# One fixed expert in place of two in a mixture of 16: five token-wide and eleven gathered experts a layer, with all gathers ahead of the second expert

## The chip, the core and the metric

The kernel runs on one core of one Trainium2 chip. The metric is the time of one execution on the device, in microseconds (us). The engines are TensorE (PE, matrix products), VectorE (DVE), ScalarE (ACT), GpSimd (POOL) and SyncE (SP, which issues nearly all loads of weights). A product lands in one of eight PSUM banks; everything else lives in SBUF.

## The reference, cut to what matters

The program has two blocks of two layers each, on 256 tokens of width 1024. The second block runs, in each layer, a mixer, a layer norm, a mixture of 16 experts and another layer norm. The change concerns the mixture (MoE) alone:

```python
def hierarchical_moe(x, w_grp, b_grp, w_rt, b_rt, w_gate, w_up, w_down):
    p_grp = jax.nn.softmax((x @ w_grp + b_grp).astype(jnp.float32), axis=-1)
    g = jnp.argmax(p_grp, axis=-1)
    ...
    top_val, top_idx = lax.top_k(logits, TOPK_IN_GROUP)
    w_e = jax.nn.softmax(top_val, axis=-1) * w_g[..., None]
    expert_id = g[..., None] * EXPERTS_PER_GROUP + top_idx
    combine = jnp.sum(jax.nn.one_hot(expert_id, N_EXPERTS, dtype=jnp.float32) * w_e[..., None], axis=2)

    def per_sequence(args):
        xs, cs = args
        h = jax.nn.silu(jnp.einsum('sd,edf->sef', xs, w_gate)) * jnp.einsum('sd,edf->sef', xs, w_up)
        return jnp.einsum('sef,efd->sd', h * cs[..., None].astype(h.dtype), w_down)
```

There are four groups of four experts. Each token picks one group, and two experts inside it; an expert's hidden width is 256.

## The kernel before

**Number form.** Each float32 operand of a product is kept as a high and a low part, and a product is three matmuls: high by high, low by high, high by low. A chunk of weights (1 MB, 128 partitions x 2048) lands in one of three buffers of `ring`. ACT casts its high part (L1722), DVE subtracts it for the low part (L1869), both into one of three split buffers: slots 0 and 1 are the halves of `wH` and `wL`, slot 2 is `XHL`, which holds the parts of X until all tokens are gathered. `next_split` takes the least recently used of the slots that it is allowed (`slots`), and the cast then waits for the end of that slot's previous user (`split_prev`).

**Loading.** SP goes through the list of chunks in the order in which PE will use them, and issues chunk n (L1225) when chunk n-3 is split. Of an expert that is known only at run time it first waits for `ids_ready` and loads the expert's number (L1209).

**Experts.** In a layer, 16 places are run in the order of `SEQ`. "S" is a fixed expert and "D" one of four experts of the group that has more than 128 tokens (or of a default); both are *dense*: all 256 tokens go through. "A", "B" and "C" are three other lists of experts; their tokens, at most 128 of each list, are first *gathered* by matmuls with a one-hot `selR` (16 of `gathers`, L918, copied out of the banks by ACT as `gH` and `gL`, L1342). A dense expert has gate and up (96 matmuls 128x256, L458) and down (24 of 128x512, L1067). A gathered one has 24 of 128x512 (L1010), two transposes and 12 of 128x512 (L1048); after the last expert of a list its outputs are scattered back (L1089). Each expert needs three chunks: f1 (gate, or the first half of gate and up), f2 (up, or the second half) and dn (down). PE runs f1 and f2 of place i, then the down of place i-1, and so on.

**Order by hand.** Each engine has its own written order of `moe(l)`, and waits on the others by semaphores. At the start PE runs S0's gate and up with the router's logits inside, then `ranks`, then S1's gate and up with the first four gathers inside, and the other twelve in S0's down. Places are named below by list and number (A1 is the second expert of A), ids are the run-time experts' numbers, and `hsR` is the split hidden of a gathered expert.

```python
SEQ = [("S", 0), ("S", 1), ("D", 0), ("A", 0), ("A", 1), ("A", 2), ("D", 1), ("A", 3), ("B", 0), ("B", 1), ("D", 2),
       ("B", 2), ("B", 3), ("C", 0), ("C", 1), ("D", 3)]
```

Of the kernel before, what the change touches and what calls it, by code (L numbers as in the profile page):

```python
# [51 lines left out]
def build(nc, io, out_dram, stop=None):  # L52
    x_d, mem_d = io["x"], io["mem"]
    DEPTH, D = io["norm_pre"].shape
    S = x_d.shape[1]
# [15 lines left out]
    with ctx:  # L71
# [205 lines left out]
        def own(signal):  # L277

            made[signal.name] = made.get(signal.name, 0) + 1
            return made[signal.name]  # L280
# [90 lines left out]
        def out_key(i):  # L371
# [14 lines left out]
                  "y_high", "first_done", "scattered"))  # L386


        SEQ = [("S", 0), ("S", 1), ("D", 0), ("A", 0), ("A", 1), ("A", 2), ("D", 1), ("A", 3), ("B", 0), ("B", 1), ("D", 2),
               ("B", 2), ("B", 3), ("C", 0), ("C", 1), ("D", 3)]  # L390
        FIRST = dict(D=0, A=GE, B=2 * GE, C=3 * GE, S=N_EXP - 2)
        place_of = lambda i: FIRST[SEQ[i][0]] + SEQ[i][1]
        dense = lambda i: SEQ[i][0] in "SD"
        nth_dense = {i: sum(dense(a) for a in range(i)) for i in range(N_EXP) if dense(i)}
# [11 lines left out]
        def _(eng):  # L406
# [466 lines left out]
            def moe(l):  # L873
# [34 lines left out]
                def gathers(lo, hi):  # L908

                    if lo == 0:  # L910
                        eng.wait_ge(sel_ready, nth(pe, sel_ready))
                        for _ in range(T):
                            eng.wait_ge(xl_ready, nth(pe, xl_ready))
                    for j in range(lo, hi):
                        k, a = j // 2, j % 2
                        ps = open_bank(eng, ("gx", l, j))
                        for t in range(T):
                            last = mm(ps[:, 0:SLOTS], XHL[:, a, t * D + k * P:t * D + (k + 1) * P], selR[:, t, :],  # L918
                                      start=t == 0, stop=t == T - 1)
                        last.then_inc(*fills(("gx", l, j)))  # L920
                    if hi == 2 * KT:
                        slot_user[2] = ("gx", l, hi - 1)

                def combine():

                    eng.wait_ge(combine_ready, nth(pe, combine_ready))
                    ps = open_bank(eng, ("ct", l))
                    for t in range(T):
                        last = nc.tensor.transpose(ps[0:N_EXP, t * P:(t + 1) * P], comb[:, t, :], ident)
                    last.then_inc(*fills(("ct", l)))  # L930

                def weights(pair):

                    if pair == 0:
                        eng.wait_ge(com_split, nth(pe, com_split))
                    ps = open_bank(eng, ("cb", l, "moe", pair))
                    for a in range(2):
                        c = place_of(dense_at[2 * pair + a])
                        row = permR[:, c:c + 1].to_broadcast([N_EXP, P])
                        mm(ps[:, a * S:(a + 1) * S], row, comR[:, 0, :], start=True, stop=False)  # L940
                        last = mm(ps[:, a * S:(a + 1) * S], row, comR[:, 1, :], start=False, stop=True)
                    last.then_inc(*fills(("cb", l, "moe", pair)))
# [25 lines left out]
                            last = nc.tensor.transpose(ps[:, j * P:(j + 1) * P], selR[:, t, q * P:(q + 1) * P].bitcast(F32), ident)  # L968
                        last.then_inc(*fills(("st", l, b)))

                three = lambda i, part: (0, 1, 2) if i > 2 or (i, part) == (2, 1) else (0, 1)

                def whose(i):

# [52 lines left out]
                def down_weights(i, end):  # L1027

                    tiles_ = next_split(eng, [(0, None, ("moe_w_down_2", l, whose(i), 0, CT))], end, CW,
                                        (0, 1, 2) if i else (0, 1), by_scalar("dn", i))  # L1030
                    noted("dn", i)
                    assert i < N_EXP - 2 or split_slot[-1] < 2
                    return tuple(a.rearrange("p (k n) -> p k n", k=CT) for a in tiles_)
# [59 lines left out]
                    elif (t, half) == (T - 1, 1):  # L1093
                        last.then_inc(scattered, 1)

                def first_gathers():

                    combine()
                    gathers(0, 4)

                front(0, logits, None, (counts,))
                ranks()
                front(1, None, first_gathers)
                weights(0)
                gathers(4, 10)
                down(0, lambda: gathers(10, 16))

                def placed_weights():

# [207 lines left out]
        def _(eng):  # L1317
# [20 lines left out]
            def copy_out(key, dst, width=512, scale=1.0, part=P):  # L1338

                eng.wait_ge(*filled_at(key))  # L1340
                ps = banks[items[key][0]]
                act(dst, ps[0:part, 0:width], ACT.Copy, scale=scale).then_inc(*empties(key))  # L1342
# [361 lines left out]
            def moe(l):  # L1704
# [29 lines left out]
                def gathered(lo, hi):  # L1734

                    for j in range(lo, hi):
                        copy_out(("gx", l, j), (gH, gL)[j % 2][:, j // 2, :], SLOTS)

                def pair_weights(pair):

                    copy_out(("cb", l, "moe", pair), cbt[:, 2 * pair:2 * pair + 2, :].rearrange("p e n -> p (e n)"))

                gate_of(0)
                high("f1", 1)
                eng.wait_ge(rt_arg, nth(ac, rt_arg))
                act(rt[:, 96:104], rt[:, 96:104], ACT.Exp).then_inc(rt_exp, 1)
                eng.wait_ge(rt_exp, own(rt_exp))
                high("f2", 1)
                eng.wait_ge(rt_arg2, nth(ac, rt_arg2))
                act(rt[:, 106:108], rt[:, 106:108], ACT.Exp).then_inc(rt_exp2, 1)  # L1750
                eng.wait_ge(rt_exp2, own(rt_exp2))
                high("dn", 0)
                gate_of(1)
                copy_out(("ct", l), comT, S, part=N_EXP)
                gathered(0, 4)
                pair_weights(0)
                gathered(4, 10)
                high("f1", 2)
                gathered(10, 16)
                high("f2", 2)  # L1760
                pair_weights(1)
                pair_weights(2)
# [82 lines left out]
        def _(eng):  # L1845
# [654 lines left out]
            def moe(l):  # L2500
# [59 lines left out]
                for b in range(N_GRP):  # L2560
# [2 lines left out]
                        stt(ptab_now, ptab[:, b, :], o_b, ptab_now, ALU.mult, ALU.add)  # L2563
                    ins.then_inc(ve_done, 1)
                    eng.wait_ge(ve_done, own(ve_done))
                v.tensor_copy(ids[:, 0:N_EXP - 2], ptab_now[0:1, N_EXP:2 * N_EXP - 2]).then_inc(ids_ready, 1)
                eng.wait_ge(ids_ready, own(ids_ready))
                v.tensor_copy(permR[:, :], ptab_now[:, 0:N_EXP]).then_inc(ve_done, 1)
                eng.wait_ge(ve_done, own(ve_done))
# [6 lines left out]
                for q, (scale, base) in enumerate(((over[:, 1:2], 1), (over_at[:, 1:2], 2), (over[:, 0:1], 0))):  # L2576
                    done = ve_done if q < 2 else mask_ready
                    stt(gmask[:, :, q:q + 1], gdiff[:, :, q:q + 1], scale, go[:, :, base:base + 1], ALU.mult, ALU.add).then_inc(done, 1)
                    eng.wait_ge(done, own(done))
                split("f1", 1)  # L2580
                eng.wait_ge(*filled_at(("rk", l)))
                v.tensor_copy(rank[:, :, :], banks[items[("rk", l)][0]][:, 0:8].rearrange("p (t q) -> p t q", t=T))\
                    .then_inc(*empties(("rk", l)))
# [4 lines left out]
                    for t in range(T):  # L2588
                        ins = ts(selR[:, t, q * P:(q + 1) * P], iota, rank[:, t, q:q + 1], gmask[:, t, q:q + 1], ALU.is_equal, ALU.mult)
                ins.then_inc(sel_ready, 1)  # L2590
                split("f2", 1)

                def gate_part(i):

# [17 lines left out]
                first_max(EM, red(2), k16, o2, N_EXP)  # L2612
                tt(rt[:, 106:108], red(2), red(1), ALU.subtract).then_inc(rt_arg2, 1)
                eng.wait_ge(rt_arg2, own(rt_arg2))
                eng.wait_ge(rt_exp, nth(ve, rt_exp))
                v.tensor_reduce(red(3), gd, AX_X, ALU.add).then_inc(ve_done, 1)
                eng.wait_ge(ve_done, own(ve_done))
# [54 lines left out]
                def y_low(q):  # L2672

                    for half in range(2):
# [2 lines left out]
                        tt(yR[:, 1, c], banks[items[("y", l, q, half)][0]][:, :], yR[:, 0, c], ALU.subtract)\  # L2677
                            .then_inc(*empties(("y", l, q, half)))

                split("dn", 0)  # L2680
                gate_part(1)
                eng.wait_ge(*emptied_at(("ct", l)))
                split_tile(comR[:, 0, :], comR[:, 1, :], comT, com_split)
                weighed(0)
                up_part(1)
                split("f1", 2)
# [57 lines left out]
def shape_constants(HD, T, S, N_BUCKETS, CMP_BLOCK, CMP_STRIDE, N_EXP):  # L2744
    p = np.arange(P)[:, None]
    c = np.arange(P)[None, :]
    t, q = np.arange(T)[None, :, None], np.arange(S)[None, None, :]
    early = [p == c, (p // HD == c // HD) / HD]
    early += [p // (1 << i) == c // (1 << i) for i in range(7)]
    early += [np.where(p >= c, 0.0, NEG)]  # L2750
    turn = np.where((c == p - 32) & (c % HD < 32), -1.0, 0.0) + ((c == p + 32) & (c % HD >= 32))
    n = np.arange(16)[None, None, :]
    later = np.where(P * t + p[:, :, None] < q, 0.0, NEG)
    table = np.zeros((P, 4, 32))
    for b, experts in enumerate(([2, 3, 14, 15, 4, 5, 6, 7, 8, 9, 10, 11, 12, 13], [4, 5, 6, 7, 8, 9, 10, 11, 12, 13, 14, 15, 2, 3],
                                 [8, 9, 10, 11, 4, 5, 6, 7, 12, 13, 14, 15, 2, 3], [12, 13, 14, 15, 4, 5, 6, 7, 8, 9, 10, 11, 2, 3])):
        for at, e in enumerate(experts + [0, 1]):
            table[e, b, at] = 1.0
        table[:, b, N_EXP:N_EXP + len(experts)] = experts
    late = [turn, p >= c, later[:, 0], later[:, 1, P:], table]  # L2760
    late += [np.where(P * t + p[:, :, None] >= CMP_STRIDE * n + CMP_BLOCK - 1, 0.0, NEG)]
    late += [np.float32(ROPE_THETA) ** (-(p % (HD // 2)).astype(np.float32) / np.float32(HD // 2))]
    late += [np.broadcast_to(N_EXP - np.arange(N_EXP), (P, N_EXP))]
    rel = np.zeros((N_BUCKETS + 1, 2 * S))
    rel[N_BUCKETS] = NEG
    for b, lo, hi in t5_segments(N_BUCKETS, P):
        rel[b, lo + S - 1:hi + S - 1] = 1.0
        rel[N_BUCKETS, lo + S - 1:hi + S - 1] = 0.0
    flat = lambda parts: np.concatenate([np.asarray(a, np.float32).reshape(P, -1) for a in parts], 1)
    return flat(early), flat(late), rel.astype(np.float32)  # L2770
# [49 lines left out]
```

## Time and profile before

| | us |
|---|---|
| median of 3 runs | 1428.42 |
| lowest and highest run | 1426.92, 1430.79 |
| profiled execution | 1424.81 |
| its span in the trace | 1422.7 |
| granted TensorE clock, mean | 0.991 |

The span counts from the first to the last traced instruction of the profiled execution; its own time is 2.1 us longer. The numbers of the rows are microseconds from the start of the span. The second block's layer 0 has its MoE from about 832 to 1050, layer 1 from about 1195 to 1416. In the MoE of layer 0 the gates of the places start at: D0 875.72, A0 896.48, A1 907.55, A2 915.99, D1 926.12, A3 940.70, B0 951.73, B1 960.20, D2 970.56, B2 985.55, B3 996.59, C0 1005.05, C1 1015.73, D3 1026.48.

### The profile page before, as it was taken

The numbers are of one execution on the slowest core, as the hardware profiler recorded it, in microseconds if no ns is written. First come the engines' busy times: TensorE is split into PE (matmuls) and PEld (weight loads), VectorE is DVE, ScalarE is ACT, GpSimd is POOL, SyncE is SP. The second block draws the span as 40 slices with busy tenths as digits, with TensorE's granted clock in tenths as the row PEclk, the third lists the DMA queues.
The fourth block names the chain that finished last, engine by engine and source line by source line (L and its number), as shares of the span: only waits on it lengthen the run. The fifth ranks groups of instructions, "written<-read, shape, count | busy, mean of one in ns | idle before, by whom it ended". The sixth has DMA issues, their size and how long they took to land.

```text
span 1422.7 us, 22648 instructions
## 1 busy us (share of the span) xinstructions
PE 1348.6 (95%) x9134; PEld 1207.2 (85%) x9134; DVE 1096.2 (77%) x1432; ACT 606.0 (43%) x877; POOL 61.3 (4%) x70
## 2 busy tenths in 40 slices
PE   7999999998999999999999989999989988999997
PEld 6999889997998988997997779888779767888876
DVE  7788797577887898667878895777876688667786
ACT  4534432335243332333216445555631463455664
POOL 1110100003000000000200020000000002000000
PEclk9999999999999999999999999999999999999999
DMA  8535744534544533543652134888855405468882
GB/s 264 175 119 177 252 140 157 169 128 133 178 149 152 204 132 129 191 171 93 201 191 76 60 123 144 276 282 275 295 169 182 148 18 161 142 214 280 282 280 105
DMA packets 194999, 249.65 MB, mean 175 GB/s; under 512 B 5786, under 2 KB 168858, under 8 KB 194896
## 3 DMA queue, kind: packets, MB, share of 16 engines
q1 hardware_dynamic: 189136, 227.66, 48.5%
q0 software_dynamic: 5072, 18.73, 3.7%
q8 instruction: 73, 1.20, 0.3%
q10 hardware_dynamic: 688, 1.82, 0.3%
q14 instruction: 30, 0.25, 0.0%
HBM read 246.09 MB, written 2.10 MB: 174 GB/s over the span
## 4 chain that ended last, share of the span: by engine, by line
PE 63%; DVE 21%; ACT 6%; DMA 6%; issue 3%; POOL 1%; SPq 0%; DVEq 0%; ACTq 0%; POOLq 0%
PE bank L458 34%; PE bank L482 7%; DVE wL L1869 7%; PE bank L676 4%; PE bank L1067 4%; PE bank L1010 3%; ACT wH L1722 2%; DMA ring<-in_moe_w_down 2%; DVE wH L1867 2%; DMA ring<-in_w_in 1%; PE bank L1048 1%; DVE proj L2039 1%; DMA ring<-in_moe_w_up 1%; PE bank L508 1%; PE bank L556 1%
## 5 line engine op out<-in xcount | busy, mean ns | idle before, releaser
L1869 DVE TENSOR_TENSOR wL<-ring,wH 128x2048 fp32r<-128x2048 f32 x181 | 419.2, 2316 | 92.6 <-ACT wH L1722 73.4
L458 PE MATMUL bank<-hH,wH 128*128 128x256 f32 x1648 | 477.4, 290 | 12.6 <-DVE wL L1869 12.5
L458 PE MATMUL bank<-hL,wH 128*128 128x256 f32 x1648 | 466.1, 283 | 0.0
L458 PE MATMUL bank<-hH,wL 128*128 128x256 f32 x1648 | 466.0, 283 | 0.0
L458 PEld LDWEIGHTS bank<-hH,wH 128*128 128x128 f32 x1648 | 315.7, 192 | 23.6 <-DVE wL L1869 18.4
L458 PEld LDWEIGHTS bank<-hL,wH 128*128 128x128 f32 x1648 | 315.8, 192 | 1.1 <-issue 0.2
L458 PEld LDWEIGHTS bank<-hH,wL 128*128 128x128 f32 x1648 | 315.7, 192 | 0.0
L1722 ACT ACTIVATE wH<-ring 128x2048 fp32r<-128x2048 f32 x65 | 124.7, 1918 | 74.2 <-PE bank L1067 17.5
L1867 DVE CAST wH<-ring 128x2048 fp32r<-128x2048 f32 x68 | 83.5, 1228 | 33.4 <-PE bank L458 16.0
L1447 ACT ACTIVATE big<-bank 128x512 f32<-128x512 f32 x40 | 23.9, 597 | 148.3 <-PE bank L458 148.2
L1869 DVE TENSOR_TENSOR XHL<-ring,XHL 128x2048 fp32r<-128x2048 f32 x28 | 64.1, 2289 | 12.5 <-ACT XHL L1722 12.1
L482 PE MATMUL bank<-wH,hH 128*128 128x512 f32 x176 | 69.9, 397 | 0.1
L482 PE MATMUL bank<-wL,hH 128*128 128x512 f32 x176 | 68.6, 390 | 0.0
L482 PE MATMUL bank<-wH,hL 128*128 128x512 f32 x176 | 68.5, 389 | 0.0
L1722 ACT ACTIVATE XHL<-ring 128x2048 fp32r<-128x2048 f32 x28 | 53.8, 1922 | 30.8 <-PE bank L458 15.9
L1067 PE MATMUL bank<-wH,hidR 128*128 128x512 f32 x192 | 63.7, 398 | 2.5 <-DVE L L2605 2.4
L2233 DVE SCALAR_TENSOR_TENSOR L<-big,bank 128x512 f32<-128x512 f32 x32 | 22.0, 688 | 51.4 <-PE bank L676 51.2
L2039 DVE SCALAR_TENSOR_TENSOR proj<-convs,PC,proj 128x256 f32<-128x256 f32 x120 | 58.2, 485 | 4.3
L1048 PE MATMUL bank<-wH,hsR 128*128 128x512 f32 x160 | 53.0, 392 | 0.7 <-DVE hsR L2669 0.7
L1432 ACT ACTIVATE wH<-ring 128x2048 fp32r<-128x2048 f32 x20 | 38.2, 1912 | 32.7 <-PE bank L458 17.3
L1010 PE MATMUL bank<-XHL,gH 128*128 128x512 f32 x160 | 50.8, 399 | 0.1
L458 PE MATMUL bank<-hH,XHL 128*128 128x256 f32 x256 | 48.1, 284 | 2.3 <-DVE hsR L2669 2.3
(451 smaller groups left out, 2214.0 us busy)
## 6 DMA issues: line engine op xcount, KB each, us to landing
ring<-in_w_gate SPq DMA_DIRECT2D x40, 1024.0 KB, 5.0
ring<-in_w_in SPq DMA_DIRECT2D x34, 1024.0 KB, 5.4
ring<-in_moe_w_down SPq DMA_DIRECT2D x32, 1024.0 KB, 5.1
ring<-in_moe_w_gate SPq DMA_DIRECT2D x40, 512.0 KB, 3.9
ring<-in_moe_w_up SPq DMA_DIRECT2D x40, 512.0 KB, 4.9
ring<-in_moe_w_gate SPq DMA_DIRECT2D x12, 1024.0 KB, 5.4
ring<-in_moe_w_up SPq DMA_DIRECT2D x12, 1024.0 KB, 5.9
ring<-in_sb_w_in SPq DMA_DIRECT2D x12, 1024.0 KB, 5.0
```

What stands on the lines that cost most here:

```text
L458: last = mm(ps[:, m * CW:m * CW + (width if token_major else S)], a, b, start=k == 0 and i == 0, stop=k == KT - 1 and i == 2)
L482: last = mm(ps[t][:, :], a[:, kk, t * P:(t + 1) * P], b[:, k, :], start=kk == 0 and i == 0, stop=kk == KT - 1 and i == 2)
L676: last = mm(ps[:, m * S:(m + 1) * S], wb[:, k, (2 * j + m) * P:(2 * j + m + 1) * P], YT[:, n, k, :], start=k == 0, stop=k == CT - 1)
L1010: last = mm(ps[:, :], h[:, kk, q * P:(q + 1) * P], w[:, k, :], start=kk == 0 and n == 0, stop=kk == KT - 1 and n == 2)
L1048: last = mm(acc[key][:, :], hsR[:, nth_sparse[i] % 2, a, k * P:(k + 1) * P], w[:, k, half * 512:(half + 1) * 512], start=i == first_of[q] ...
L1067: last = mm(acc[key][:, :], hidR[:, nth_dense[i] % 2, a, k * S + t * P:k * S + (t + 1) * P], w[:, k, half * 512:(half + 1) * 512], start=i ...
L1432: act(split_tiles(split_slot[n])[0], ring[:, splits[n] % RING, :], ACT.Copy).then_inc(act_high, 1)
L1447: act(gates[:, n % GSLOTS, :], ps[:, :], ACT.Tanh, scale=0.5).then_inc(*empties(("gate", l, g)))
L1722: act(split_tiles(split_slot[n])[0], ring[:, splits[n] % RING, :], ACT.Copy).then_inc(act_high, 1)
L1867: v.tensor_copy(high, raw_w).then_inc(ve_done, 1)
L1869: tt(low, raw_w, high, ALU.subtract).then_inc(split_ready, 1)
L2039: ins = stt(c, u, w, c, ALU.mult, ALU.add)
```

## The change

The second fixed expert goes; eleven experts are gathered in place of ten, and five are dense in place of six. The order of places is new, the table that deals out the experts has a place more, and one id more is looked up. On PE all 16 gathers stand behind `ranks` and ahead of the second expert. ACT and DVE follow: the second expert's casts and low parts move behind router steps and copies of gathered tokens. The slots that a chunk may use change from the third place on. In all PE has 258 instructions fewer.

```diff
-        SEQ = [("S", 0), ("S", 1), ("D", 0), ("A", 0), ("A", 1), ("A", 2), ("D", 1), ("A", 3), ("B", 0), ("B", 1), ("D", 2),
-               ("B", 2), ("B", 3), ("C", 0), ("C", 1), ("D", 3)]
-        FIRST = dict(D=0, A=GE, B=2 * GE, C=3 * GE, S=N_EXP - 2)
+        SEQ = [("S", 0), ("D", 0), ("D", 1), ("A", 0), ("A", 1), ("A", 2), ("A", 3), ("B", 0), ("D", 2), ("B", 1), ("B", 2),
+               ("B", 3), ("C", 0), ("C", 1), ("C", 2), ("D", 3)]
+        FIRST = dict(D=0, A=GE, B=2 * GE, C=3 * GE, S=N_EXP - 1)
...
-                three = lambda i, part: (0, 1, 2) if i > 2 or (i, part) == (2, 1) else (0, 1)
+                three = lambda i, part: (0, 1, 2) if i >= 2 else (0, 1)
...
                     tiles_ = next_split(eng, [(0, None, ("moe_w_down_2", l, whose(i), 0, CT))], end, CW,
-                                        (0, 1, 2) if i else (0, 1), by_scalar("dn", i))
+                                        (0, 1, 2) if i < N_EXP - 2 else (0, 1), by_scalar("dn", i))
...
-                def first_gathers():
-
-                    combine()
-                    gathers(0, 4)
-
                 front(0, logits, None, (counts,))
                 ranks()
-                front(1, None, first_gathers)
-                weights(0)
-                gathers(4, 10)
-                down(0, lambda: gathers(10, 16))
+                gathers(0, 2 * KT)
+                front(1, combine, lambda: weights(0))
+                down(0)
...
                 gate_of(0)
-                high("f1", 1)
                 eng.wait_ge(rt_arg, nth(ac, rt_arg))
                 act(rt[:, 96:104], rt[:, 96:104], ACT.Exp).then_inc(rt_exp, 1)
                 eng.wait_ge(rt_exp, own(rt_exp))
-                high("f2", 1)
+                high("f1", 1)
+                gathered(0, 8)
                 eng.wait_ge(rt_arg2, nth(ac, rt_arg2))
                 act(rt[:, 106:108], rt[:, 106:108], ACT.Exp).then_inc(rt_exp2, 1)
                 eng.wait_ge(rt_exp2, own(rt_exp2))
+                gathered(8, 2 * KT)
+                high("f2", 1)
+                copy_out(("ct", l), comT, S, part=N_EXP)
                 high("dn", 0)
                 gate_of(1)
-                copy_out(("ct", l), comT, S, part=N_EXP)
-                gathered(0, 4)
                 pair_weights(0)
-                gathered(4, 10)
                 high("f1", 2)
-                gathered(10, 16)
                 high("f2", 2)
...
-                split("f1", 1)
                 eng.wait_ge(*filled_at(("rk", l)))
...
                 ins.then_inc(sel_ready, 1)
-                split("f2", 1)
...
                 eng.wait_ge(rt_arg2, own(rt_arg2))
+                split("f1", 1)
                 eng.wait_ge(rt_exp, nth(ve, rt_exp))
...
+                split("f2", 1)
+                eng.wait_ge(*emptied_at(("ct", l)))
+                split_tile(comR[:, 0, :], comR[:, 1, :], comT, com_split)
                 split("dn", 0)
                 gate_part(1)
-                eng.wait_ge(*emptied_at(("ct", l)))
-                split_tile(comR[:, 0, :], comR[:, 1, :], comT, com_split)
...
-    for b, experts in enumerate(([2, 3, 14, 15, 4, 5, 6, 7, 8, 9, 10, 11, 12, 13], [4, 5, 6, 7, 8, 9, 10, 11, 12, 13, 14, 15, 2, 3],
-                                 [8, 9, 10, 11, 4, 5, 6, 7, 12, 13, 14, 15, 2, 3], [12, 13, 14, 15, 4, 5, 6, 7, 8, 9, 10, 11, 2, 3])):
-        for at, e in enumerate(experts + [0, 1]):
+    for b, experts in enumerate(([1, 2, 3, 15, 4, 5, 6, 7, 8, 9, 10, 11, 12, 13, 14], [4, 5, 6, 7, 8, 9, 10, 11, 12, 13, 14, 15, 1, 2, 3],
+                                 [8, 9, 10, 11, 4, 5, 6, 7, 12, 13, 14, 15, 1, 2, 3], [12, 13, 14, 15, 4, 5, 6, 7, 8, 9, 10, 11, 1, 2, 3])):
+        for at, e in enumerate(experts + [0]):
```

Where the change moves instructions shows best at two places. A row is a line of the program, the operation, out<-in and shape; in brackets stand the semaphores that it waits for (`bankN_filled`: a product of PE in bank N is complete; `chunkN_landed`: the load into ring buffer N is there; `h_ready`, `hs_high`, `g_tanh`, `s_tanh`, `act_high`: steps of DVE and ACT).

On SP, the start of the MoE of layer 0; before:

```order
L1225 DMA ring<-in_moe_w_gate 128x8x256 [waits split_ready]
L1225 DMA ring<-in_moe_w_up 128x8x256 [waits split_ready]
L1225 DMA ring<-in_moe_w_gate 128x8x256 [waits split_ready]
L1225 DMA ring<-in_moe_w_up 128x8x256 [waits split_ready]
L1225 DMA ring<-in_moe_w_down 128x2x1024 [waits split_ready]
L1209 TENSOR_LOAD proj [waits ids_ready,split_ready]
```

after:

```order
L1221 DMA ring<-in_moe_w_gate 128x8x256 [waits split_ready]
L1221 DMA ring<-in_moe_w_up 128x8x256 [waits split_ready]
L1205 TENSOR_LOAD proj [waits ids_ready,split_ready]
L1205 ISA x2
L1221 ISA
L1221 DMA ring<-in_moe_w_gate 128x8x256
```

The first wait for the ids stands ahead of the third chunk in place of the sixth.

On ACT, the last steps of the MoE of layer 1; the three rows `<-ring` are the casts of D3's up, of the 15th place's down and of D3's down. Before, D3's gate is in bank 0, its up in bank 4:

```order
L1722 ACTIVATE XHL<-ring 128x2048 [waits bank0_filled,chunk0_landed,s_tanh]
L1722 ACTIVATE wH<-ring 128x2048 [waits down_done,chunk1_landed,act_high]
L1798 ACTIVATE hsR<-bank 128x256 [waits bank6_filled,bank0_filled,act_high]
L1731 ACTIVATE L<-bank 128x512 [waits bank4_filled,h_ready,hs_high]
L1722 ACTIVATE wH<-ring 128x2048 [waits bank4_filled,chunk2_landed,g_tanh]
```

After, D3's gate is in bank 1, its up, and before it the products of C2, in bank 4:

```order
L1718 ACTIVATE wH<-ring 128x2048 [waits bank4_filled,chunk0_landed,s_tanh]
L1718 ACTIVATE wH<-ring 128x2048 [waits bank1_filled,chunk1_landed,act_high]
L1794 ACTIVATE hsR<-bank 128x256 [waits down_done,bank4_filled,act_high]
L1727 ACTIVATE L<-bank 128x512 [waits bank1_filled,h_ready,hs_high]
L1718 ACTIVATE wH<-ring 128x2048 [waits bank4_filled,chunk2_landed,g_tanh]
```

The cast of the 15th place's down waited for an earlier down and now waits for bank 1, D3's gate; that of D3's down now waits for bank 4 filled by D3's up.

## Rows read from the trace of the kernel before

**Rows 1.** The page, part 4: shares of the chain that ended last.
```profile
PE 63%; DVE 21%; ACT 6%; DMA 6%; issue 3%; POOL 1%; SPq 0%; DVEq 0%; ACTq 0%; POOLq 0%
```

**Rows 2.** Windows: stretch, us, PE, PEld, DVE, ACT, POOL busy (count), PEclk, DMA, GB/s.
```profile
880.00:1040.00 160.00, 156.47 (x868) 134.63 (x869) 118.62 (x94) 92.66 (x75) 0.00 (x0) 1.00 0.81 271
```

**Rows 3.** Timeline, PE: start, us, engine line op out<-in, [idle before <-releaser].
```profile
907.55 0.39 PE L1010 MATMUL bank<-wH,gH 128*128 128x512 f32 x1
...
915.99 0.39 PE L1010 MATMUL bank<-wH,gH 128*128 128x512 f32 x1
...
926.12 0.39 PE L458 MATMUL bank<-hH,wH 128*128 128x256 f32 x1 [1.09 <-DVE wL L1869]
...
937.95 0.40 PE L1048 MATMUL bank<-wH,hsR 128*128 128x512 f32 x1
...
990.99 0.40 PE L1067 MATMUL bank<-wH,hidR 128*128 128x512 f32 x1
...
996.59 0.39 PE L1010 MATMUL bank<-wH,gH 128*128 128x512 f32 x1
```

**Rows 4.** Timeline, the ring's turn (SP, DVE), PE in B3 to C1; one DMA issue.
```profile
913.22 2.29 DVE L1869 TENSOR_TENSOR wL<-ring,wH 128x2048 fp32r<-128x2048 f32 x1 [0.74 <-ACT wH L1722]
...
916.25 0.38 SPq L1225 DMA_DIRECT2D ring<-in_moe_w_gate  x1
...
ring<-in_moe_w_gate SPq DMA_DIRECT2D x1, 1024.0 KB, 5.4
...
923.77 2.29 DVE L1869 TENSOR_TENSOR wL<-ring,wH 128x2048 fp32r<-128x2048 f32 x1 [1.87 <-ACT wH L1722]
...
1390.06 2.29 DVE L1869 TENSOR_TENSOR wL<-ring,wH 128x2048 fp32r<-128x2048 f32 x1 [2.92 <-ACT wH L1722]
...
1005.05 0.39 PE L1010 MATMUL bank<-wH,gH 128*128 128x512 f32 x1
...
1015.73 0.50 PE L1010 MATMUL bank<-wH,gH 128*128 128x512 f32 x1 [1.50 <-DVE wL L1869]
```

**Rows 5.** Timeline, the start of layer 0's MoE.
```profile
846.29 0.16 DVE L2566 CAST proj<-proj 1x14 int32<-1x14 f32 x1
...
850.46 1.63 DVE L2589 TENSOR_SCALAR selR<-proj 128x128 fp32r<-128x128 f32 x6
...
859.27 1.65 PE L918 MATMUL bank<-selR,XHL 128*128 128x384 f32 x8
...
860.33 0.47 ACT L1342 ACTIVATE gH<-bank 128x384 fp32r<-128x384 f32 x1
...
875.72 0.28 PE L458 MATMUL bank<-hH,wH 128*128 128x256 f32 x1
```

**Rows 6.** Timeline: D2's up, then D3 and the end of layer 0's MoE.
```profile
976.98 0.36 PE L458 MATMUL bank<-hH,XHL 128*128 128x256 f32 x1 [0.30 <-DVE hsR L2669]
...
1026.48 0.39 PE L458 MATMUL bank<-hH,wH 128*128 128x256 f32 x1
...
1031.85 0.42 DVE L2669 TENSOR_TENSOR hsR<-bank,hsR 128x256 fp32r<-128x256 f32 x1
...
1033.46 1.91 ACT L1722 ACTIVATE wH<-ring 128x2048 fp32r<-128x2048 f32 x1
...
1038.51 0.69 DVE L2605 TENSOR_TENSOR L<-L,bank 128x512 f32<-128x512 f32 x1 [0.71 <-PE bank L458]
...
1041.26 0.47 PE L1067 MATMUL bank<-wH,hidR 128*128 128x512 f32 x1
...
1045.53 0.70 PE L1089 MATMUL bank<-yR,selT 128*128 128x512 f32 x2 [1.24 <-DVE yR L2677]
```

**Rows 7.** PE around an idle stretch, and windows of PE alone: stretch, us, busy, PEclk, DMA, GB/s.
```profile
828.20 1.04 PE L420 MATMUL bank<-early,X 128*128 128x128 f32 x4 [2.99 <-DVE X L2295]
...
828.00:832.00 4.00, 3.68 (x18) 0.57 0.02 7
1015.70:1017.00 1.30, 1.27 (x6) 1.00 0.31 123
```

More of the change, by code:

```diff
@@ L937, in weights @@
                     for a in range(2):
+                        if 2 * pair + a not in dense_at:
+                            continue
                         c = place_of(dense_at[2 * pair + a])
@@ L1739, in pair_weights @@
                 def pair_weights(pair):
-                    copy_out(("cb", l, "moe", pair), cbt[:, 2 * pair:2 * pair + 2, :].rearrange("p e n -> p (e n)"))
+                    n = len(range(2 * pair, min(2 * pair + 2, len(dense_at))))
+                    copy_out(("cb", l, "moe", pair), cbt[:, 2 * pair:2 * pair + n, :].rearrange("p e n -> p (e n)"), n * S)
                 gate_of(0)
-                high("f1", 1)
                 eng.wait_ge(rt_arg, nth(ac, rt_arg))
@@ L2565, in moe @@
                     eng.wait_ge(ve_done, own(ve_done))
-                v.tensor_copy(ids[:, 0:N_EXP - 2], ptab_now[0:1, N_EXP:2 * N_EXP - 2]).then_inc(ids_ready, 1)
+                v.tensor_copy(ids[:, 0:N_EXP - 1], ptab_now[0:1, N_EXP:2 * N_EXP - 1]).then_inc(ids_ready, 1)
                 eng.wait_ge(ids_ready, own(ids_ready))
```

## Prediction

> **What bounds the kernel now.** I read the chain of waits first: of the chain that ended last TensorE (PE) has 63%, VectorE (DVE) 21% and DMA 6% [rows 1]. Then the busy time of the stretch that changes, most of the mixture (MoE) of layer 0: PE works 156.47 of 160 us there, at full clock, while DVE, ScalarE (ACT) and the DMA engines have slack [rows 2]. So in the MoE a matmul less is time less, so long as the weights are there. Then the timeline, row by row, for the price of an expert and for each place where PE stands still: the waits of over 1 us there, as 1.09 at 926.12 and 1.50 at 1015.73, end with the DVE row "wL" (a weight chunk's low part) [rows 3, 4], so the bound changes from PE to the chain that brings a weight chunk (DMA, ACT cast, DVE low part) wherever cheap experts follow one another.
>
> **Gain: one dense expert becomes a gathered one.** A dense expert has gate and up from 926.12 to 937.95, 11.83 us, and down from 990.99 to 996.59, 5.60: together 17.43. A gathered one, down of its forerunner included, takes 907.55 to 915.99, 8.44 [rows 3]. **-9.0 a layer**, on PE.
>
> **Cost 1: longer runs of gathered experts.** Each expert needs three chunks of 1 MB through three ring buffers, and SyncE (SP) issues chunk n only when chunk n-3 is split. Starved, one turn of the ring is: DVE low part from 913.22 to 915.51, DMA issued at 916.25, landing 5.4 us later, then the ACT cast (1.91, the row at 1033.46 [rows 6]) and the next low part from 923.77; 10.55 from one to the next [rows 4]. PE needs 8.44 for a gathered expert, 14 to 17 for a dense one (with its forerunner's down). So a run of gathered experts eats the lead that the dense one before it built up. What before shows: the interval A2 to D1 is 10.13 (915.99 to 926.12; 1.7 lost), C0 to C1 is 10.68 (2.2), C1 to D3 10.75, with a 1.98 us scatter in it, so 0.3 [rows 3, 4, 6]. The first two intervals of a run lose nothing (A0's holds a dense down, the ring is ahead by it). I take 1.5 for a run's third, 2.05 (10.5 less 8.45) for each later one, 0.1 where the scatter fills it. Runs before: A0 A1 A2, A3 B0 B1, B2 B3 C0 C1; lost 1.7+2.2+0.3 = 4.2. After: A0 to B0 (five), 1.5+2.05+2.05 = 5.6; B1 to C2 (six), 1.5+2.05+0.1+2.05 = 5.7. 11.3 less 4.2: **+7.1**. Bounds: 0, if the ring keeps up with the runs; +10, if each turn is as in layer 1, where DVE idled 2.92 before a low part in place of 1.87 [rows 4].
>
> **Cost 2: the head.** Before, the first five chunks of the MoE belong to the two fixed experts and load early. Now the third is D0's gate and must be looked up: SP waits for the ids (cast at 846.29) and loads the value. With 0.74 from then to the issue, as from 915.51 to 916.25 [rows 4], it goes out at 847.2, lands 852.6, ACT is done at 854.5 and DVE at 856.9. Meanwhile all 16 gathers stand ahead of D0's gate on PE. They can begin when the one-hot is made (850.46 and 1.63: 852.1). A gather is two matmuls, and eight matmuls take 1.65, so eight gathers have filled the eight banks at 855.4. Their copies, 0.47 each, stand on ACT behind the cast that ends at 854.5, so the eighth copy is out at 858.3 and the last gather at 858.8 [rows 4, 5]. D0's gate starts there, its up waits about 1 us for its low part (cast behind 16 copies, to 862.0), so gate and up end at 871.6, S0's down (5.6) and the row matmuls (0.6) at 877.8. Before, the same point, two dense gates and ups, one down and all gathers done, is 875.72 [rows 5]. **+2**, bounds 0 (copies as fast as in before's gaps) and +4 (the last dense chunk waits too).
>
> **Cost 3: the tail.** The three split buffers are taken least recently used, and from the 15th expert on the down chunk may not use the third, which the next layer needs. Before, C1's down (the 15th) took a buffer whose user was an earlier down; only the last down waited, for D3's gate. After, the rotation has shifted (shown above in the order of ACT): C2's down takes the buffer of D3's gate, and D3's down that of D3's up. With G the start of D3's gate, the gate ends at G+6.2 (half of 11.83 and the drain); the cast of C2's down ends at G+8.1, its low part at G+10.4. But D3's up needs the bank that C2's products leave, and the DVE step that empties it (hsR, 0.42) follows that low part on DVE's queue: G+11.0. Before, D2's up waits for that same step, 0.30 us [rows 6]. Now D3's up stands still from G+6.1 to G+11.1, **+5.0**. It ends at G+17.1; only then the cast of D3's down runs (1.91), then its low part (2.29), to G+21.4, and the steps that make the hidden from 1038.51 on, 2.75 to the first down matmul at 1041.26: G+24.1. Before that is 1026.48 to 1041.26, G+14.8 [rows 6]. **+9.3** in all, of which PE idles 5.0 and 4.1. In layer 0 the 1.24 us that the last scatter waits for DVE [rows 6] is hidden by it: -1.2, once. Bounds: 0, if the casts do not wait as the order has it; +11 if the low parts queue behind another.
>
> **Cost 4: the clock.** Behind a PE idle of 2.99 the granted clock of the next 4 us was 0.57 in the mean, near the lower of its two levels (1.2 and 2.4 GHz): 4 x 0.43 = 1.7 us of full work lost [rows 7]. Behind the 1.50 idle at 1015.73 it was 1.00 at once. The two new idles (5.0, 4.1) are of the first sort, those of cost 1 (2.05) of the second: 2 x 1.7, **+3.4**. Bounds 0 and +6.
> The Trainium skill ("TensorE: Matmul & The Clock Gate", section "HAM oscillation — how this bites in real kernels") says of waits for DMA in a matmul loop that they let the clock fall again and again. [...]
>
> **Free.** The matmuls that lay the combine weights on rows lose one of six experts, about 0.1 us each; the table, ids and reordered softmax steps on DVE are as many as before, under PE's ranks and D0's 11.8 us of gate and up. If that cover went, under 1 us.
>
> **Sum.** -9.0 + 7.1 + 2.0 + 9.3 + 3.4 = +12.8 a layer, 25.6 for two, less 1.2: +24.4. On the profiled execution (1424.81, span 1422.7 and 2.1 around it) 1449.2. The median of the three runs is 3.6 above it: 1452.8, so **1452**.
>
> **Rivals.**
> *The ring keeps up.* If the chunks of one expert, issued 2.5 to 3 us apart, overlap enough that a run loses nothing more than now, cost 1 goes: -14.2, **1438**. For it: DMA engines have slack [rows 2]. Against: the 10.55 turn is one chunk's own chain, whatever the others do, and before already lost 2.2 in one interval [rows 4]. 8%.
> The Trainium skill ("DMA: Bandwidth & Descriptors", section "Anatomy of one DMA — SWDGE (gpsimd) path") gives about 2.0 us and bytes over 436 GB/s for one transfer, 4.4 us for 1 MB as an estimate; the trace has 5.4 for SP's [rows 4], and with 4.4 each starved interval would lose 1 us less, 1440 or so in all.
>
> *The clock holds.* Without cost 4: -6.8, **1445**. For it: the idles lie between stretches of dense work. Against: the 0.57 behind the shorter idle of 2.99 [rows 7]. 20%.
>
> *The casts in the tail do not wait* (the other side). Were C2's and D3's down split while D3's gate runs, costs 3 and 4 would go, 12.7 a layer: the sum is -9.0+7.1+2.0 = 0.1 a layer, no change, **1428**; and faster than before, up to 1414, if the ring also keeps up. It decides at one place, the buffer of the 15th down: free before D3's gate ends, or not. Against: the order says it waits for the gate's bank. 5%, and 2% for both.
>
> *Starved turns as in layer 1.* Each costs about a us more, and idles near 3 would be followed by a lower clock, as the 2.99 was [rows 7]: +6 a layer, **1464** and up. For it: the 2.92 is of layer 1 [rows 4]. 8%.
>
> *It does not do what it says*, no dense expert less on PE: 1%, since PE has 258 instructions fewer.
>
> **How the numbers follow.** The forecast, 1452 (1448 to 1457 by its bounds), has 56%. The range takes in the clock rival and the starved one's lower part, and the ring's upper: 1440 to 1464. Measured differences under 0.3% (4 us) tell nothing from no change. Faster by more: 2% for the double case and a little for a gain none of my steps sees, 3%. Same: 5%. Slower: 92%.
>
> **What would show it.** In the trace of after: an interval of 8.4 from A0 to A1 less the down ahead, 10.5 from A3 to B0 and from B3 to C1; D1's gate 2 us later against the start of the MoE; D3's up with an idle of 5 us before it, released by DVE hsR, and the last down with 4 us, released by DVE; clock 0.5 behind both. I am wrong if D3's gate, up and down follow each other without a gap, or if intervals in the runs stay near 8.4.

## The result, and the profile after

The changed kernel takes 1448.86 us (median of 4 runs, 1446.13 to 1453.39) against 1427.67 before (4 runs): a ratio of 1.0154, 95% interval 1.0136 to 1.0172, **21.2 us slower**. Its profiled execution took 1446.13, with a span of 1444.3.

The chain of waits answers to [rows 1]: PE has given up three points, ACT and DMA have gained three between them.

```profile
PE 60%; DVE 20%; ACT 8%; DMA 7%; issue 3%; SPq 1%; POOL 1%; DVEq 0%; ACTq 0%; POOLq 0%
```

The work ahead of a MoE is not changed, yet S0's gate in layer 0 starts at 835.12 in the profile of before, at 836.25 in that of after, and at 839.91 and 839.46 in e1 and e5, two of the experiments below; so the traces are compared stage by stage, from a mark inside the MoE to the next. All values in us, from the starts of PE's matmuls:

| stage | layer 0 before | after | layer 1 before | after | foreseen a layer |
|---|---|---|---|---|---|
| head: last row of `ranks` to the third dense gate (D0; after D1) | 26.35 | 28.69 | 26.31 | 28.56 | +2 |
| body: from there to D3's gate | 150.76 | 148.90 | 153.97 | 147.83 | -9.0 + 7.1 |
| tail: D3's gate to the start of the last down | 14.78 | 26.67 | 14.78 | 26.18 | +9.3, and the clock |
| last down and scatter | 9.17 | 9.22 | 7.69 | 9.06 | the rest of the clock; -1.2 in layer 0 |

**The tail.** PE in the timeline of after, layer 0, columns as in [rows 3]; the first row is D3's gate, the second its up, the third the last down:

```profile
1028.09 0.38 PE L458 MATMUL bank<-hH,wH 128*128 128x256 f32 x1 [1.56 <-DVE wL L1865]
...
1039.22 0.55 PE L458 MATMUL bank<-hH,wH 128*128 128x256 f32 x1 [4.90 <-DVE hsR L2664]
...
1054.76 0.57 PE L1069 MATMUL bank<-wH,hidR 128*128 128x512 f32 x1 [4.37 <-DVE hidR L1885]
```

In [rows 6] neither wait is there: D2's up waited 0.30, and D3's last down came 14.78 behind its gate. ACT and DVE in the same stretch show who held them up:

```profile
1034.44 1.91 ACT L1718 ACTIVATE wH<-ring 128x2048 fp32r<-128x2048 f32 x1 [5.23 <-PE bank L458]
...
1047.76 1.92 ACT L1718 ACTIVATE wH<-ring 128x2048 fp32r<-128x2048 f32 x1 [10.37 <-PE bank L458]
...
1036.45 2.29 DVE L1865 TENSOR_TENSOR wL<-ring,wH 128x2048 fp32r<-128x2048 f32 x1 [4.84 <-ACT wH L1718]
...
1038.66 0.42 DVE L2664 TENSOR_TENSOR hsR<-bank,hsR 128x256 fp32r<-128x256 f32 x1
```

The cast of C2's down (1034.44) was released by PE's gate, the low part by the cast, and `hsR` (1038.66), which frees the bank that D3's up writes, stood behind the low part on DVE. The cast of D3's down (1047.76) was released by D3's up.

**The clock.** Windows of PE alone (stretch, us, busy, granted clock, DMA share, GB/s) behind the first of these waits, behind the second, and behind waits of 0.96 and 1.83 in a run:

```profile
1039.00:1041.00 2.00, 1.78 (x8) 0.50 0.48 123
1041.00:1043.00 2.00, 2.00 (x12) 0.50 1.08 381
1043.00:1047.00 4.00, 4.00 (x29) 0.78 0.03 10
...
1056.00:1058.00 2.00, 2.00 (x6) 0.50 0.30 102
...
929.30:930.50 1.20, 1.19 (x5) 1.00 0.37 143
940.10:941.50 1.40, 1.33 (x6) 1.00 0.09 35
```

D3's up lasted from 1039.22 to 1047.48 (the first down matmul behind it), 8.26 in place of some 5.8; the last down and scatter took 9.22 though the 1.24 wait of [rows 6] was gone.

**The runs.** PE, the starts of A2, A3, B0 and D2 in layer 0:

```profile
919.22 0.39 PE L1012 MATMUL bank<-wH,gH 128*128 128x512 f32 x1
...
929.32 0.50 PE L1012 MATMUL bank<-wH,gH 128*128 128x512 f32 x1 [0.96 <-DVE wL L1865]
...
940.17 0.50 PE L1012 MATMUL bank<-wH,gH 128*128 128x512 f32 x1 [1.83 <-DVE wL L1865]
...
950.85 0.39 PE L458 MATMUL bank<-hH,wH 128*128 128x256 f32 x1 [1.03 <-DVE wL L1865]
```

The intervals are 10.10, 10.85 and 10.68; the one before, A1 to A2, was 8.44. (The bracket is less than what an interval lost: the rest is waits inside the expert.) The run's DVE rows have the ring's turn of [rows 4] again, 10.86 from one low part of f1 to the next:

```profile
926.97 2.29 DVE L1865 TENSOR_TENSOR wL<-ring,wH 128x2048 fp32r<-128x2048 f32 x1 [1.73 <-ACT wH L1718]
...
937.83 2.29 DVE L1865 TENSOR_TENSOR wL<-ring,wH 128x2048 fp32r<-128x2048 f32 x1 [2.62 <-ACT wH L1718]
```

### The profile page after: what moved, and what is told of

It is laid out like the page before. It is cut to its first block, busy times and chain, and to the rows that moved or that the text cites. A ratio compares the mean times of both kernels' runs of the same rounds, so it can differ in the third digit from the quotient of the medians.

```text
span 1444.3 us, 22336 instructions
## 1 busy us (share of the span) xinstructions
PE 1340.7 (93%) x8966; PEld 1194.9 (83%) x8966; DVE 1091.7 (76%) x1428; ACT 605.6 (42%) x879; POOL 61.3 (4%) x70
## 4 chain that ended last, share of the span: by engine, by line
PE 60%; DVE 20%; ACT 8%; DMA 7%; issue 3%; SPq 1%; POOL 1%; DVEq 0%; ACTq 0%; POOLq 0%
PE bank L458 32%; DVE wL L1865 8%; PE bank L482 7%; PE bank L676 4%; PE bank L1069 4%; ACT wH L1718 3%; DMA ring<-in_moe_w_up 3%; PE bank L1012 2%; DMA ring<-in_moe_w_gate 2%; DVE wH L1863 2%; DMA ring<-in_w_in 1%; DVE proj L2035 1%; PE bank L508 1%; PE bank L556 1%; DVE X L2291 1%
## 5 line engine op out<-in xcount | busy, mean ns | idle before, releaser
L458 PE MATMUL bank<-hH,wH 128*128 128x256 f32 x1712 | 498.4, 291 | 24.5 <-DVE wL L1865 14.6
L458 PE MATMUL bank<-hL,wH 128*128 128x256 f32 x1712 | 486.3, 284 | 0.0
L458 PE MATMUL bank<-hH,wL 128*128 128x256 f32 x1712 | 486.2, 284 | 0.0
L458 PEld LDWEIGHTS bank<-hL,wH 128*128 128x128 f32 x1712 | 330.5, 193 | 1.1 <-issue 0.2
L1718 ACT ACTIVATE wH<-ring 128x2048 fp32r<-128x2048 f32 x65 | 124.7, 1919 | 102.7 <-PE bank L458 39.1
L1012 PE MATMUL bank<-wH,gH 128*128 128x512 f32 x176 | 71.4, 406 | 6.1 <-DVE wL L1865 5.9
L1012 PE MATMUL bank<-wH,gL 128*128 128x512 f32 x176 | 68.9, 392 | 0.0
L1012 PE MATMUL bank<-wL,gH 128*128 128x512 f32 x176 | 68.8, 391 | 0.0
L1050 PE MATMUL bank<-XHL,hsR 128*128 128x512 f32 x240 | 58.8, 394 | 4.9 <-DVE hsR L2664 4.8
L1050 PEld LDWEIGHTS bank<-XHL,hsR 128*128 128x128 f32 x240 | 44.1, 188 | 17.9 <-DVE XHL L1865 7.7
```

The costliest lines, as they stand in the source:

```text
L458: last = mm(ps[:, m * CW:m * CW + (width if token_major else S)], a, b, start=k == 0 and i == 0, stop=k == KT - 1 and i == 2)
L1012: last = mm(ps[:, :], h[:, kk, q * P:(q + 1) * P], w[:, k, :], start=kk == 0 and n == 0, stop=kk == KT - 1 and n == 2)
L1050: last = mm(acc[key][:, :], hsR[:, nth_sparse[i] % 2, a, k * P:(k + 1) * P], w[:, k, half * 512:(half + 1) * 512], start=i == first_of[q] ...
L1718: act(split_tiles(split_slot[n])[0], ring[:, splits[n] % RING, :], ACT.Copy).then_inc(act_high, 1)
```

## The experiments

Medians, and ratios to the runs of the kernel before on the same chip:

| label | median us | ratio, 95% interval |
|---|---|---|
| e1_tail_slot | 1428.55 | 0.9999 (0.9985 to 1.0013) |
| e2_tail_ids | 1421.09 | 0.9953 (0.9938 to 0.9967) |
| e3_before_ids | 1423.80 | 0.9967 (0.9954 to 0.9981) |
| e4_before_long_runs | 1436.51 | 1.0060 (1.0038 to 1.0082) |
| e5_no_look_up | 1419.95 | 0.9948 (0.9929 to 0.9967) |
| e6_half_loads | 1405.03 | 0.9844 (0.9828 to 0.9861) |
| e7_half_casts | 1412.26 | 0.9901 (0.9879 to 0.9924) |
| e8_before_ids_half_casts | 1418.20 | 0.9930 (0.9913 to 0.9946) |

**Is it the tail?** One rule of the changed kernel is altered:

```diff
-                three = lambda i, part: (0, 1, 2) if i >= 2 else (0, 1)
+                three = lambda i, part: (2,) if (i, part) == (N_EXP - 1, 1) else (0, 1, 2) if i >= 2 else (0, 1)
```

> The changed kernel, with one rule of slots altered: D3's up goes into the third split buffer (XHL, last used by the down of the 14th place), so that C2's down (the 15th) and D3's down no longer have to take the buffers of D3's gate and up at once. Theory (the tail costs 12 us a layer): D3's up follows its gate without the 4.9 us idle, the last down starts about 15 us after D3's gate in place of 26.7, no granted clock of 0.5 behind it; 12 us less a layer, about 1424 to 1426. Rival (the time is lost in the longer runs of gathered experts, the tail's waits would only move elsewhere): at least 1440.

20 us go, and the kernel is as fast as the one before. PE, D3's gate, up and last down in layer 0 of e1:

```profile
1030.52 0.39 PE L458 MATMUL bank<-hH,wH 128*128 128x256 f32 x1 [1.54 <-DVE wL L1865]
...
1037.88 0.35 PE L458 MATMUL bank<-hH,XHL 128*128 128x256 f32 x1 [1.12 <-DVE hsR L2664]
...
1046.64 0.47 PE L1069 MATMUL bank<-wH,hidR 128*128 128x512 f32 x1
```

The last down starts 16.1 behind the gate (15.3 in layer 1), not 26.7; the 4.90 is a 1.12, and the last down follows without a wait. From the start of S0's gate to that of the last scatter's matmuls, layer 0 takes 214.7 before, 227.1 after, 215.3 in e1; layer 1 215.7, 225.1 and 214.1. So the tail, its clock included, is nearly all of the result. e1 gave 1428.55, not the 1424 to 1426 expected, and the rival's 1440 is ruled out. By its stages e1 is 22.8 below after (11.8 and 11.0); its first MoE starts 3.7 later (839.91 for 836.25), by what comes ahead of it.

**Is a run bound by the ring's turn?** SP loads an expert's number before it waits for the ring buffer:

```diff
             for i, (parts, _, _, _) in enumerate(chunks):
+                parts = [(at, n, expert_rows(*src) if isinstance(src, tuple) else src) for at, n, src in parts]
                 if i >= RING:
...
                 for at, n, src in parts:
-                    if isinstance(src, tuple):
-                        src = expert_rows(*src)
```

> e1_tail_slot, and SyncE loads the number of a run-time expert before it waits for the ring buffer, not after. Theory (a starved run goes at the pace of one turn of the ring: low part, number, issue, landing, cast, low part): the issue follows the low part 0.5 to 0.7 us sooner, so each of some seven starved intervals a layer is 0.5 to 0.7 shorter (10.5 to about 9.9); 7 to 10 us in all against e1, about 1416. Rival (the landing is set by the traffic of all chunks together and takes longer as issues come closer): within 2 us of e1.

> The kernel before, with the same earlier load of the number on SyncE and nothing else. Theory of the ring's turn: its runs are shorter, with three to four starved intervals a layer, so 2 us less a layer, 4 in all: about 1424. Rival: no change, 1428.

Both differences came out as expected: 7.5 below e1, and 4.2 below before (the 1416 was reckoned from an e1 of 1424 to 1426). In e2 the issue follows a low part that ends at 919.00 at once, where after has 0.74 between them (918.74 to 919.48, as in [rows 4]); the low part and SP's row in e2:

```profile
916.71 2.29 DVE L1864 TENSOR_TENSOR wL<-ring,wH 128x2048 fp32r<-128x2048 f32 x1 [0.74 <-ACT wH L1717]
...
919.17 0.38 SPq L1220 DMA_DIRECT2D ring<-in_moe_w_gate  x1
```

The intervals A2, A3, B0 to D2 are 9.49, 9.77 and 9.91.

The other way round, the kernel before with nothing but the order of places altered:

```diff
-        SEQ = [("S", 0), ("S", 1), ("D", 0), ("A", 0), ("A", 1), ("A", 2), ("D", 1), ("A", 3), ("B", 0), ("B", 1), ("D", 2),
-               ("B", 2), ("B", 3), ("C", 0), ("C", 1), ("D", 3)]
+        SEQ = [("S", 0), ("S", 1), ("D", 0), ("D", 1), ("A", 0), ("A", 1), ("A", 2), ("A", 3), ("B", 0), ("D", 2),
+               ("B", 1), ("B", 2), ("B", 3), ("C", 0), ("C", 1), ("D", 3)]
```

> The kernel before (two fixed experts, six dense, ten gathered), with only the order of places altered: S0 S1 D0 D1, A0 A1 A2 A3 B0, D2, B1 B2 B3 C0 C1, D3. It does the same work in two runs of five gathered experts in place of runs of three, three and four. Theory (a run's third interval loses 1.5, each later one 2, one with a scatter nothing): 5.6 and 3.7, 9.3 a layer, in place of 4.2 and 7.4 measured in the two layers of before: 7 us more, about 1435, with intervals near 10.5 from the third of each run on. Rival (the ring keeps up as well, and only the number of gathered experts counts): no change, 1428, intervals near 8.4.

8.5 us slower, for the same work. The starts of A2, A3, B0 and D2 in e4, on PE:

```profile
935.44 0.39 PE L1010 MATMUL bank<-wH,gH 128*128 128x512 f32 x1
...
945.37 0.50 PE L1010 MATMUL bank<-wH,gH 128*128 128x512 f32 x1 [1.00 <-DVE wL L1869]
...
956.08 0.50 PE L1010 MATMUL bank<-wH,gH 128*128 128x512 f32 x1
...
966.80 0.39 PE L458 MATMUL bank<-hH,wH 128*128 128x256 f32 x1 [1.26 <-DVE wL L1869]
```

The intervals are 9.93, 10.71 and 10.72, and in the second run from B3 on 10.23, 10.39 and 10.90 (with a scatter).

Then the landing itself. In SP's loop of e2, for the chunks of gathered experts:

```diff
+                    if i in half_loads:
+                        k = src.shape[1] // 2
+                        dst, src = dst[:, 0:k, :], src[:, 0:k, :]
```

> e2_tail_ids, but of each chunk of a gathered expert only half is loaded; the other half of the ring buffer keeps old weights (that part of the weights is left out; casts, low parts and products are the same). Theory (a run goes at the pace of the ring's turn, and the landing is the largest part of it): the landing falls from 5.4 to about 3.5, the turn to about 8, under PE's 8.44, so every interval in a run falls to 8.4 (10.4 with a scatter): the 7 us a layer that e2 still loses in its runs go, about 1407. Rival (cast and low part, by their place in ACT's and DVE's order, set the pace): within 4 us of e2, 1417 to 1421.

1405.03: 16.1 below e2, where 14 was expected. The starts of A2 to B0 and of D2 in e6, on PE:

```profile
920.62 0.39 PE L1012 MATMUL bank<-wH,gH 128*128 128x512 f32 x1
...
929.03 0.39 PE L1012 MATMUL bank<-wH,gH 128*128 128x512 f32 x1
...
937.45 0.39 PE L1012 MATMUL bank<-wH,gH 128*128 128x512 f32 x1
...
947.03 0.38 PE L458 MATMUL bank<-hH,wH 128*128 128x256 f32 x1 [1.01 <-DVE wL L1870]
```

8.41 and 8.42: PE's own pace. Only the interval up to D2, whose chunks are loaded whole, still loses 1.1. The issues of a run have come down with their size (columns: KB each, us to landing), in after:

```profile
ring<-in_moe_w_down SPq DMA_DIRECT2D x2, 1024.0 KB, 6.3
ring<-in_moe_w_gate SPq DMA_DIRECT2D x3, 512.0 KB, 3.9
ring<-in_moe_w_up SPq DMA_DIRECT2D x3, 512.0 KB, 4.9
```

and in e6:

```profile
ring<-in_moe_w_down SPq DMA_DIRECT2D x2, 512.0 KB, 4.0
...
ring<-in_moe_w_gate SPq DMA_DIRECT2D x3, 256.0 KB, 2.8
ring<-in_moe_w_up SPq DMA_DIRECT2D x3, 256.0 KB, 3.0
```

**A shorter turn without leaving anything out.** The cast (ACT) and the low part (DVE) of a chunk in two halves, at every place where ACT casts one; the first and the last of these edits:

```diff
-                    act(split_tiles(split_slot[n])[0], ring[:, splits[n] % RING, :], ACT.Copy).then_inc(act_high, 1)
+                    for h in range(2):
+                        c = slice(h * KT * CW // 2, (h + 1) * KT * CW // 2)
+                        act(split_tiles(split_slot[n])[0][:, c], ring[:, splits[n] % RING, c], ACT.Copy).then_inc(act_high, 1)
+                    own(act_high)
                     eng.wait_ge(act_high, own(act_high))
...
                     if cast_by_scalar[n]:
-                        eng.wait_ge(act_high, nth(ve, act_high))
+                        assert width == CW
+                        for h in range(2):
+                            c = slice(h * KT * CW // 2, (h + 1) * KT * CW // 2)
+                            eng.wait_ge(act_high, nth(ve, act_high))
+                            ins = tt(low[:, c], raw_w[:, c], high[:, c], ALU.subtract)
+                        ins.then_inc(split_ready, 1)
+                        continue
```

> e2_tail_ids, and each cast by ACT and each low part by DVE of such a chunk is done in two halves, so that DVE starts on the first half while ACT casts the second. Theory (the turn is a chain, each link counts): the turn is 0.8 to 0.9 us shorter, in some five intervals a layer, 8 to 10 us in all, about 1412, in spite of a little more time on DVE. Rival (DVE's added instructions and waits take it back): 1420 or more.

> e3_before_ids with the same halves: the kernel before, with six dense and ten gathered experts, on a faster ring. Theory: it has three or four starved intervals a layer, 0.8 less in each, about 5 in all: 1418. Against e7 it then shows what the exchange of a dense for a gathered expert is worth on a faster ring: 9 less on PE, 2.5 more in the head, some 2 to 3 more in the runs, 1 in the tail, so e7 3 us a layer below e8. Rival (the exchange is worth nothing there either): e7 and e8 within 2 us.

1412.26 and 1418.20, both as expected: what the runs of layer 0 lose falls from 12.1 in after to 7.5 in e2 and 3.0 in e7 (intervals over 8.44, or over 10.23 where there is a scatter). e7 is 1% faster than the kernel before (ratio 0.9901), and 5.9 below e8, the kernel before with the same two helps. So the exchange of a dense expert for a gathered one does pay once tail and ring are mended: some 3 us a layer by the medians, whose single runs overlap (1411.05 to 1416.71 and 1415.36 to 1420.19). By the stages it is more, 5.2 and 6.3 (S0's gate to the last scatter's matmuls: 204.7 and 204.6 in e7, 209.9 and 211.0 in e8), but e7's first MoE starts 3.2 later.

**What does the look-up cost in the head?** In e2, the second place takes a fixed number:

```diff
-                    return ("at", SEQ[i][1]) if SEQ[i][0] == "S" else ("by", place_of(i))
+                    return ("at", i) if i < 2 else ("by", place_of(i))
```

> e2_tail_ids, but the second place runs expert 1 by a number fixed in the program, not the one looked up (which expert runs there is what it leaves out; the work is the same in kind and size). My account of the head (2.3 and 2.7 us longer in the two layers): it is mostly the order, PE waiting 2.0 us for the one-hot with nothing else to run, and up's low part behind 16 copies; the look-up only delays the cast in front of the first copies: 0.6 us a layer, at most 1.2 with the up; 1419 to 1420. Rival (the look-up is what the head costs): 2.5 a layer, about 1416.

The median, 1419.95, is where I expected it, 1.1 below e2, but with intervals that overlap it decides nothing. The stage does, and it speaks for the rival: from the last `ranks` matmul to D1's gate e2 takes 28.86 and 28.49 in the two layers, e5 27.75 and 26.18; before had 26.35 and 26.31. In layer 1 the look-up is all of the head's excess. In layer 0 it is 1.1 of 2.5, and PE's windows during the gathers of e5 say why, layer 0 and layer 1:

```profile
854.60:859.00 4.40, 4.35 (x16) 0.62 0.00 0
...
1215.00:1218.00 3.00, 2.88 (x16) 1.00 0.02 5
```

Behind the same wait for the one-hot (2.00 and 1.99) the clock was low in layer 0 and full in layer 1: the 32 matmuls of the gathers took 7.41 and 5.84, and that is the 1.57 by which the two heads differ.

## Why the prediction was right, point by point

The forecast was +24.4 on the profiled execution and 1452; measured are +21.3 and 1448.86.

**Cost 3, the tail: right, mechanism and size.** D3's up was to start at G+11.1: it did at 1039.22, G+11.13, with a 4.90 wait released by `hsR` where 5.0 was foreseen. The second wait was to be 4.1 and was 4.37. The cast of D3's down came at G+19.7 rather than G+17.1, since D3's up ran at the lower clock; that is cost 4's. e1 changes one buffer and nothing else, and takes the second wait away and the first down to 1.12 (0.31 in layer 1).

**Cost 4, the clock: right in its sum.** 3.4 was the price, 1.7 for each idle; the up's 2.4 over (8.26 for 5.8) and 1.3 in the last down and scatter (9.22 for 9.17 less the 1.24 wait) make 3.7 in layer 0, and by the same count 1.9 and 1.4 make 3.3 in layer 1. Both idles were followed by a granted 0.50, and they went together in e1, so the clock alone was not priced by a run of its own. Behind the runs' waits of 0.96, 1.83 and 1.03 the clock stayed at 1.00 (two windows above; it was 1.00 from 857.10 to 1037.80). The Trainium skill ("TensorE: Matmul & The Clock Gate", section "HAM oscillation — how this bites in real kernels") has waits for DMA in a matmul loop drop the clock, waits of some 3 to 5 us each. The trace agrees for the two idles of 4.90 and 4.37; the runs' waits, at most 1.83, are shorter than those of that section and cost no clock here. One wait of 1.99 ahead of the gathers did (last section).

**Cost 1, the runs: right for the changed kernel, mis-sized for layer 1 of before.** 11.3 a layer was foreseen; by the intervals the runs of after lose 12.1 in layer 0 and 11.1 in layer 1. For before I took 4.2 for both layers, from layer 0 (4.6 by the same count). In layer 1 it was 5.7, and the ups of D1 and D2 waited another 2 (against 0.30 in [rows 6]); PE in layer 1 of before:

```profile
1296.21 0.36 PE L458 MATMUL bank<-hH,XHL 128*128 128x256 f32 x1 [0.98 <-DVE hsR L2669]
...
1341.92 0.35 PE L458 MATMUL bank<-hH,XHL 128*128 128x256 f32 x1 [1.03 <-DVE hsR L2669]
```

After has no such waits. So the body of layer 1 fell by 6.1, where 1.9 was foreseen and 1.9 measured in layer 0. The two bodies came 4.2 under the forecast, heads and tails together 1.1 over it, so this term is the 3 us by which the forecast was high: the trace of before had those rows, but I priced its runs from one layer.

**The gain: right.** With -9.0 and the runs as measured (+7.5 in layer 0, +3.4 in layer 1) the bodies come to -1.5 and -5.6, against -1.9 and -6.1. e6, with its runs at PE's pace, shows the same from the other side: its layers, from S0's gate to the last scatter's matmuls, are 11.2 and 10.9 shorter than those of e1, about what the runs had lost.

**Cost 2, the head: right in size, wrong in how it splits.** +2 was foreseen, +2.3 and +2.3 measured, and the steps fit: the load for D0's gate goes out at 848.65, lands at 854.2, the copies run from 856.16, and the gate starts behind the last gather at 860.10, 1.3 later than foreseen in a MoE that starts 1.1 later.

```profile
848.65 0.40 SPq L1221 DMA_DIRECT2D ring<-in_moe_w_gate  x1
...
854.21 1.91 ACT L1718 ACTIVATE wH<-ring 128x2048 fp32r<-128x2048 f32 x1 [9.94 <-DMA ring<-in_moe_w_gate]
...
856.16 0.50 ACT L1338 ACTIVATE gH<-bank 128x384 fp32r<-128x384 f32 x1
```

But before e5 I had put this down to the order of the gathers more than to the look-up, and there the step fell: without the look-up the new order costs nothing in layer 1 (26.18 against 26.31).

**The rivals.** "The ring keeps up" is refuted by the intervals and by e4 and e6. "The clock holds" is refuted by the windows. "The casts in the tail do not wait" was to give 1428, no change: the casts did wait, and e1, which frees them, gives that time, 1428.55. "Starved turns as in layer 1" did not come: the intervals of layer 1 (9.92 to 10.51) are no longer than those of layer 0.

**What stays open.** The runs of layer 1 in before had an interval of 12.0 (C1 to D3), which after has not. The trace puts it down to a landing: D3's first chunk was issued at 1381.10 and its cast started, released by the DMA, at 1388.04, 6.9 later, against 5.7 in layer 0 (1016.42 to 1022.11). In layer 1 of e2, e4 and e5 one interval with a scatter is as long again (11.58, 11.87 and 11.32). Why that landing is slow was not tried; nor was the clock by itself.

## What to carry to other kernels

When an exchange makes stages cheaper, look at who has to keep up with them: a gathered expert saves 9 us on PE, and a ring of three buffers with a turn of 10.5 took 7.5 of it back in one layer and 3.4 in the other, until single links of the turn were cut (the number loaded early, casts in halves). When the count of buffer users shifts by one, follow a least-recently-used rotation to its end: here it laid two chunks on the buffers of the expert still running, which cost 23 us by the stages, and one rule for one chunk brought nearly all of them back (22.8 by the stages, 20.3 by the medians). Compare stages, not only totals, when what lies ahead of the change moves by some us from one execution to the next.

## What the runs showed that I had not expected

The same idle of PE did not always have the same effect on the clock: behind the wait of 2.0 us ahead of the gathers the granted clock was 0.62 in layer 0 and 1.00 in layer 1, in e5 as above and in after too (columns as above):

```profile
852.80:856.00 3.20, 3.15 (x12) 0.62 1.09 359
...
1227.20:1230.20 3.00, 2.99 (x16) 1.00 1.10 362
```

It is no accident of one execution: the profiles of after, e1, e2, e5, e6 and e7, which have the new order, all show the lower clock at the gathers of layer 0 and none at those of layer 1. In both layers the wait comes some 23 us behind one of 2.99 for the layer norm; what tells the two apart is not shown.
